# Decoder layer on eight cores: mask ahead of norm in the recurrence, memory values staged at another address, value bank counted free two copies earlier

**Trace summary.** How to read it: one execution, slowest core, us unless ns; L and a number is a source line. 1 busy time by engine, 2 the same in 40 slices (tenths; PEclk the granted TensorE clock), 3 DMA queues, 4 the chain that set the end, 5 groups by cost and what they waited for, 6 DMA issues and landing times.

```text
span 1717.6 us, 29586 instructions; the slowest of 8 cores (1699.9 to 1717.6 us)
## 1 busy us (share of the span) xinstructions
PE 1572.3 (92%) x10436; PEld 919.1 (54%) x10436; DVE 655.0 (38%) x1108; ACT 530.6 (31%) x1061; POOL 220.8 (13%) x315
## 2 busy tenths in 40 slices
PE   2879899978988879999979999999999999999797
PEld 1445454545645456765435566666666666665343
DVE  2673533367554335555413342222222222222116
ACT  2544543464442234554313331111111111111005
POOL 1000000235335001111101000000000000001000
PEclk9999999999999999999989999999999999999999
DMA  9634232455967757887967425434434434437905
GB/s 234 203 88 65 34 50 37 86 106 114 172 124 160 154 132 119 155 144 143 170 126 118 79 44 119 74 58 72 74 59 71 74 60 71 74 60 151 236 1 221
DMA packets 93435, 186.08 MB, mean 108 GB/s; under 512 B 12240, under 2 KB 56400, under 8 KB 88400
## 3 DMA queue, kind: packets, MB, share of 16 engines
q0 software_dynamic: 39248, 116.41, 41.0%
q1 hardware_dynamic: 54048, 67.79, 12.8%
HBM read 274.67 MB, written 22.54 MB: 173 GB/s over the span
## 4 chain that ended last, share of the span: by engine, by line
PE 74%; DMA 9%; DVE 6%; ACT 5%; issue 4%; SPq 1%; DVEq 0%; POOL 0%; ACTq 0%; POOLq 0%
PE dps L617 70%; DMA xr<-x 3%; DMA wu<-wt 2%; DMA hgrn_s<-S0f 1%; DMA anat<-dcb 1%; DMA mv<-stg 1%; DMA S0f<-shgrn 1%; ACT xs L912 1%; DVE uph L1306 1%; DVE fb L1197 1%; DVE hT L1177 1%; DMA conv_p<-ufp_t 0%; PE aav L617 0%; PE asc L617 0%; ACT fs L929 0%
## 5 line engine op out<-in xcount | busy, mean ns | idle before, releaser
L617 PE MATMUL dps<-hT,wu 128*128 128x384 bf16 (+2 forms) x5376 | 938.9, 330 | 26.2 <-DVE ao L1358 11.0
L617 PEld LDWEIGHTS dps<-hT,wu 128*128 128x128 bf16 x5376 | 519.6, 99 | 384.7 <-issue 49.7
L1096 ACT ACTIVATE gt<-dps,cols 128x384 f32<-128x384 f32 x144 | 83.8, 582 | 464.3 <-PE dps L617 464.2
L1501 POOL DMA_DIRECT2D wu<-wt x132 | 71.4, 543 | 942.4 <-PE dps L617 893.3
L1431 DVE SCALAR_TENSOR_TENSOR tt<-gt,dps 128x384 f32<-128x384 f32 x96 | 53.3, 555 | 261.8 <-PE dps L617 261.8
L617 PE MATMUL dps<-wu,merged 128*128 128x512 bf16 x576 | 128.4, 385 | 11.2 <-DVE xr L1440 9.7
L617 PEld LDWEIGHTS dps<-wu,merged 128*128 128x128 bf16 x576 | 56.6, 99 | 82.9 <-issue 18.3
L1429 DVE SCALAR_TENSOR_TENSOR acc<-gt,dps 128x384 f32<-128x384 f32 x48 | 26.6, 555 | 145.7 <-PE dps L617 145.7
L617 PE MATMUL dps<-wu,hT 128*128 128x512 bf16 x288 | 66.8, 386 | 12.1 <-DMA wu<-wt 7.4
L617 PE MATMUL dps<-ob,wu 128*128 128x384 bf16 x384 | 70.3, 326 | 0.0
L617 PE MATMUL dps<-ao,wu 128*128 128x384 bf16 x384 | 70.3, 326 | 0.0
(11 more groups left out here) (196 smaller groups left out, 1572.5 us busy)
## 6 DMA issues: line engine op xcount, KB each, us to landing
wu<-wt POOLq DMA_DIRECT2D x132, 512.0 KB, 6.3
wu<-w_proj POOLq DMA_DIRECT2D x48, 256.0 KB, 5.8
xt<-x SPq DMA_DIRECT2D x9, 1024.0 KB, 12.5
xr<-x SPq DMA_DIRECT2D x9, 1024.0 KB, 24.4
y<-xr SPq DMA_DIRECT2D x9, 1024.0 KB, 3.9
xt<-xprev SPq DMA_DIRECT2D x8, 1024.0 KB, 6.1
S0f<-shgrn SPq DMA_DIRECT2D x32, 256.0 KB, 4.8
hgrn_s<-S0f SPq DMA_DIRECT2D x32, 256.0 KB, 4.4
```

The lines of the kernel that those rows point to most:

```text
L617: ins = e.matmul(out=out, lhsT=l, rhs=r, start=(i == 0), stop=(i == n - 1))
L1096: e.activation(out=gt[n % 2], in_=dps[bank_of[d_no[s]]][:, 0:384], func=AF.Tanh, scale=0.5, bias=cols[:, C_BGATE + i * 16 + f:C_BGATE + i ...
L1501: e.dma_start(out=view, in_=src).then_inc(sem, 16)
```

**Old kernel.**

| | before |
|---|---|
| all times, us | 1864.62, 1716.9, 1720.45 |
| profiled execution, its own time | 1719.16 us |
| its span (slowest core, core 3) | 1717.6 us |
| spans of the 8 cores | 1708.1, 1714.0, 1705.3, 1717.6, 1702.6, 1710.8, 1713.9, 1699.9 us |
| TensorE busy in matmul | 1572.3 us (92%) |
| VectorE, ScalarE, GpSimd busy | 655.0, 530.6, 220.8 us |
| mean share of the DMA engines | 0.88 to 0.92 from 780 to 870 us, 0.52 from 870 to 1020 us |

**Task.**

```python
h = rmsnorm(x, g_pre)
proj = h @ w_in                       # split into 10 parts
# branch A: convolution
u = c_val * sigmoid(c_glu)
dc = causal_dwconv(u, tail, conv_w, conv_b)
pA = (silu(layernorm(dc)) * silu(c_silu)) @ w_conv_out
# branch B: gated recurrence, chunkwise, 8 heads of 128x128 state
o, S_new = hgrn2_scan(q, f, v, S0)
pB = (rmsnorm(o, g_hgrn_norm) * silu(hog)) @ w_hgrn_out
# branch C: attention into 256 memory tokens
mk, mv = split(rmsnorm(mem, g_mem) @ w_mem_kv)     # both are outputs too
pC = (softmax(q mk^T / 16) mv * silu(a_silu)) @ w_attn_out
y = rmsnorm(x + (sum_i sigmoid(gate_i + b_i) * p_i) @ w_out, g_final)
```

**Patch.** The order of the steps in a recurrence tile changes from R of the tile behind, A, U to A, R of the tile behind, U, on every engine. The two staging tiles of the memory values move: the first from 189 to 192 KiB (over `tt`, no longer over `gt`), the second from 191 to 11 KiB (over buffers of the recurrence and of the output gate, whose last reader is counted by `go_dve`). The first AS step then waits for `go_dve` 24 in place of both stores and the casts, and the wait for the first staging tile's stores moves to the first write of `tt`, at the fourth MO step. The bank of the third GV block is counted free at the product that reads it last (count 5) in place of at the two small copies behind (count 6).

```diff
@@ put_core
         for n in range(8):
+            after(s0 + 2 + 2 * n, "A", hb, n)
             if n > 0:
                 after(s0 + 2 + 2 * n, "R", hb, n - 1)
-            after(s0 + 2 + 2 * n, "A", hb, n)
             after(s0 + 2 + 2 * n, "U", hb, n)
             after(s0 + 3 + 2 * n, "O", hb, n)
@@ buffers
-    stg = [Region(189 + 2 * i, 191 + 2 * i).at("stg%d" % i, (P, 512), F32) for i in range(2)]
+    stg = [Region(lo, lo + 2).at("stg%d" % i, (P, 512), F32) for i, lo in enumerate((192, 11))]
@@ bank_free
         if s[0] == "GV":
-            return gu_dve, 6 * s[1] + (1, 2, 6)[s[2]]
+            return gu_dve, 6 * s[1] + (1, 2, 5)[s[2]]
@@ ScalarE, AS
                 if n >= 2:
                     e.wait_ge(ae_dve, n - 1)
                 else:
-                    e.wait_ge(mv_out[0], 32)
-                    e.wait_ge(mv_out[1], 32)
-                    e.wait_ge(ke_dve, 12)
+
+                    e.wait_ge(go_dve, 24)
                 e.activation(out=gt[n % 2], in_=dps[bank_of[d_no[s]]][:, 0:384], func=AF.Tanh, scale=0.5).then_inc(t_act, 1)
@@ VectorE, MO
                 if n == 0:
                     e.wait_ge(se_dve, 4)
+                elif n == 3:
+
+                    e.wait_ge(mv_out[0], 32)
```

**After the run.** New time over old: 0.9889, so faster.

The median went from 1718.68 us (four runs of before) to 1700.45 us. The ratio is 0.9889, 95% interval 0.9857 to 0.9921, which is 19 us of 1718, with 14 to 25 in the interval. The forecast was 1702 us, 1693 to 1712. The profiled execution took 1698.64 us; its cores span 1682.0 to 1697.1 us, where before they spanned 1699.9 to 1717.6 us.

The account below looks back on a forecast made before the run. TensorE, busy for 92% of the span, was taken as the bound. Gains of 13.4 + 4 + 3.3 = 20.7 us on the slowest core, less a little for late weights, plus 1 to 3 us above the span, gave 1702 us, 1693 to 1712.

Parts of the forecast that it names:

- the strongest doubt in the prediction: Attention asks for weights 11 us sooner with DMA queues full; reordered recurrence delays the norm 0.6 us per tile; ends at 1724 us.
- The claim that the clock lost by the stall comes back as well: Dense step after the stall: 16 matmuls took 4.99 us at a lowered clock, others 2.60 us; those 2.4 us come back.
- the 11.0 + 2.4 us that were added up: First attention gate, slowest core: TensorE's 11.0 us stall and 2.4 us of lowered clock go, 13.4 us gained.
- The claim that the gain goes through to the end: After the stall TensorE runs without large gaps up to the last projection, so 13.4 us should reach the end.
- The claim that late weights could take back a part of it: From 847 to 868 us the DMA engines are busy for 0.88 and weights may come late; a little taken off.
- The claim on the recurrence: `po` waits nine times for the mask, 18.5 us; earlier mask helps until the state copies, 0.3 to 0.6 us each, about 4.
- The claim on the value bank: Bank of the gated value is free two copies earlier, 2 x 0.33 us; five waits give 3.3 us.
- The three terms of the slowest core: Stall with its clock loss 13.4 us, mask waits of `po` 4 us, value bank 3.3 us; sum 20.7 us.
- the forecast after deductions: From 20.7 us: slowest core ends level with neighbours near 1697, a little off for late weights, 1 to 3 us added; 1702 us.

**Why the prediction was right.**

The main cause of the 19 us is one wait that was taken away. ScalarE's first attention gate wrote over the staging tiles of the memory values, and so it waited until the last store of them had landed, 15.66 us on the slowest core, and TensorE stood still for 11.0 us behind it. With only the staging tiles moved and that wait dropped, the ratio to the kernel before was 0.9927 (0.9903 to 0.9951), 12.5 us less; with the tiles moved and the wait kept it was 1.0007 (0.9991 to 1.0024). So it is the wait and not the address. The slowest store of the changed kernel still takes 13.3 us to land on the same core, but nothing waits for it. That the wait would only change its name, the strongest doubt in the prediction, didn't come.

The claim that the clock lost by the stall comes back as well was right. On the slowest core the granted clock fell from 1.00 to 0.50 of 2.4 GHz within the idle time, between 864 and 865 us, stayed there until 874 us and was 1.00 again from 875 us; the 16 matmuls behind the stall, from 869.87 us, ran at 1.2 GHz for most of their course. Without the stall the same stretch has 1.00. The Trainium skill, TensorE: Matmul & The Clock Gate, Part 1 (The HAM clock gate), states that an idle TensorE falls to half its rate and needs sustained work to come back; the trace agrees, the lower clock coming in the idle time and going while the matmuls ran.

The size of that stall was right too: the stretch from the last staging eviction to the first merge gate became 152.8 - 139.4 = 13.4 us shorter on that core, the 11.0 + 2.4 us that were added up. The 2.4 us set 4.99 us, which run to the end of the last matmul, against 2.60 us, the distance from start to start of two such groups. Like for like it is 4.99 against 2.77 us, 2.2 us. The 0.2 us between them lie in the stall: the next group would have started 0.17 us before the end of the last one, so that its start was put off by 11.2 us. The sum is the same.

The claim that the gain goes through to the end was right: the stretch from the first merge gate to the first output eviction is 569.0 us before and 568.9 after in the median, and the output part behind it 143.9 and 144.1 us.

The claim that late weights could take back a part of it was the doubt for which a little was taken off. It didn't come: TensorE is busy for 44.4 of 45 us there, with the DMA engines at a share of 0.95 to 0.97, and the stretch is 139.4 us on every core.

The claim on the recurrence, that the mask comes earlier but helps only until the next releaser, the state copies, was right in mechanism, and in size for the waits. Nine waits of 18.5 us for the mask became nine of 14.4 us, eight of them for the state copies; about 4 us were forecast. With the new order alone the ratio was 0.9973 (0.9955 to 0.9990), 4.6 us. The view that made this possible was the timeline of one tile: mask done at 491.15 us, copies done at 490.86. The total of the waits, 18.5 us, would have promised more than four times as much. What the forecast left out is time outside the listed waits: from one `po` to the next a late tile took 9.00 us before and 8.26 us with the new order, 0.74 us less, of which the wait is only 0.50 us. What that comes to over all tiles was not resolved.

The claim on the value bank, two copies of 0.33 us at five waits, 3.3 us, was right for the waits (8.7 to 5.4 us on the same core). Its time alone couldn't be told from zero: ratio 0.9989 (0.9968 to 1.0010).

The three terms of the slowest core came to 20.7 us, the forecast after deductions to 18.5 (1720.45 to 1702), the measurement to 19 (14 to 25). That they agree so closely is partly luck. In the 27 runs of the kernel before behind the ratios of the three parts, the cores of one run lie 12 to 34 us apart, 18 in the median, and each of the eight was the slowest at least twice, so the sum of one core is good to a few us only. Nor is the slowest core always the one with the longest stall: it was in the profile of the kernel before (11.0 us), but with the new order alone the longest, 11.3 us, was on the fastest core. The prediction had the other cores gain less, with stalls of 4.3 to 9.8 us. The median core did, 10.6 us in that stretch; whether the kernel gained by its slowest or by its median core the 12.5 us (8 to 17) can't tell.

**What to carry to other kernels.**

Look in the table of waits for a long wait that happens once, and ask whether it is for data or only for a place: a buffer laid over another one that is still being stored can be moved, and the wait moves to where the place is really needed, long after. Where a wait happens many times, its total is no measure of the gain; take one instance in the timeline and see when the second releaser was ready, and measure the distance from one tile to the next as well, since it also holds the time that no row of the waits shows. The state copies showed both: written a dense step earlier on ScalarE they freed `po` by 2.6 us in all and cost `pu` 3.5 us, since the state update on VectorE stood behind the norm's product, and from one `po` to the next it stayed 8.25 us.

**What the runs showed of the hardware.**

Of the four 256 KB stores of the memory values in the kernel before, the quickest landed in 2.3 us and the slowest in 15.3 us on core 3. The last of them was issued at 852.88 us, GpSimd had begun to issue four weight loads of 512 KB at 851.12 us, and from 853 to 865 us the DMA share of the core stood at 1.05, by the profile's own count. That these loads held the store up was not tested.

What the stall cost in the clock behind it did not go by its length. On the eight cores of the kernel before the 16 matmuls behind it took 4.1 to 5.3 us, where such groups take 2.77 us at the full clock, so 1.4 to 2.5 us more: 2.2 us behind the 11.0 us of core 3, 1.4 us behind 9.8 us, and 1.7 us behind 4.3 us.
